# Queries and keys of the second mixer by seven products instead of eight, and other places and times for weight sums of the gates

### Which function is being tuned?

```python
mod = silu(cvec) @ w_mod_l + b_mod_l                 # 1024 -> 6 * 1024, for two vectors (latent, context)
sh1, sc1, g1, sh2, sc2, g2 = split(mod, 6)
h = x * (1 + sc1) + sh1
qa, ka, va, qb, kb, vb, qc, kc, vc = split(h @ w_in_l, offsets)
# mixer A on qa, ka, va; neighbourhood attention B on qb, kb, vb; grouped-query attention C on qc, kc, vc
ga, gb, gc = split(sigmoid(h @ w_gate_l + b_gate_l), 3)
y = (ga * (oa @ w_br_l[0]) + gb * (ob @ w_br_l[1]) + gc * (oc @ w_br_l[2])) @ w_o_l
# then a layer norm, a routed mixture of experts and a second layer norm
```

### What was edited?

Chunks 3 and 4 are computed by the same seven products as the gates, in four pairs of blocks of 128 channels. GpSimd makes the weight sums of each pair (`sum_turned`), ScalarE copies the first and the accumulated product, VectorE adds the other five into the queries and keys (`add_turned`). VectorE's passes over `w_mod` are cut into single ones: seven go between the merges of the first mixer, up to five behind the additions of each pair, and the rest follow. The first eight pieces have an accumulator of their own, summed by TensorE behind the second pair; the second sum stays behind chunk 5's fourth unit. In the gates, the late weight sum is written to the piece's first quarter instead of over the cross sum, after the first product instead of the second; the next pair's first sums then start after the fifth product instead of the sixth.

```diff
-MOD_ORDER = ((2, 6, 0), (0, 0, 8))
-MOD_SUMS = ((4, 1), (5, 3))
+MOD_ORDER = ((4, 4, 0), (0, 0, 8))
+MOD_SUMS = ((3, 3), (5, 3))
+FIRST_SUMMED = 1
+PASSES = ((1, 1, 1, 1, 1), (1, 1, 1, 1, 0), (1, 1, 1, 1, 1), (1, 1, 1, 1, 1))
...
-PROJECT_SLOTS = (0, 1, 2, 3, 4, 5) + 3 * (2, 3) + (0, 1) + 4 * (2, 3)
+PROJECT_SLOTS = (0, 1, 2, 3, 2, 3, 4, 5, 2, 3, 2, 3, 0, 1) + 4 * (2, 3)
...
+TURNED_BANKS = (2, 3, 2, 4, 5, 0, 1)
...
+        first_acc = [area(5632, 2048), area(8704, 2048)]
...
+                    def sum_turned(q):
+                        for i in turned_pieces(layer, q):
+                            pool.wait_ge(full[slot_of(layer, i)], 16 * loads_by(layer, i))
+                        if q >= 2:
+                            pool.wait_ge(pe_acc, turned_no(q - 2, HIGH_HIGH))
+                        (a11, a12), (a21, a22) = turned_weights(layer, q)
+                        both, cross, far = turned_sums[q % 2]
+                        ch.step(nc.gpsimd.tensor_tensor(both, a21, a22, ALU.add), g_turn)
+                        ch.step(nc.gpsimd.tensor_tensor(cross, both, a11, ALU.subtract), g_turn)
+                        ch.step(nc.gpsimd.tensor_tensor(a21, a11, a21, ALU.subtract), g_turn)
+                        ch.step(nc.gpsimd.tensor_tensor(far, a12, cross, ALU.subtract), g_turn)
...
+                            sum_turned(0)
+                            pool.wait_ge(pe_gate, gate_no(0, PAIRS - 1, LATE))
+                            pool.wait_ge(v_anorm, NT)
+                            sum_turned(1)
                             for g in range(LAT):
                                 masked_bias(0, g)
                             load_bias(1)
+                            for q in range(TILE_PAIRS, TURNED_PAIRS):
+                                sum_turned(q)
...
+                    def turned_pair(q):
...
+                            elif o == CROSS:
+                                if q:
+                                    pe.wait_ge(v_turn, turned_adds(q - 1, CROSS))
+                                pe.wait_ge(g_turn, SUMS * q + 2)
+                                weights, tokens = cross, lambda k: token_row(layer, 0, 1, k)
...
+                            for k in range(STEPS):
+                                last = mm(ps[:, TURNED_BANKS[o], 0:320], weights[:, k, :], tokens(k), k == 0 and o != HIGH_LOW, k == STEPS - 1,
+                                          frees=k < STEPS - 1, skip_group_check=o in (LOW_LOW, HIGH_LOW))
+                            last.then_inc(pe_acc, 1)
...
+                            if turned(c):
+                                for q in range(TILE_PAIRS * (c - 3), TILE_PAIRS * (c - 2)):
+                                    turned_pair(q)
+                                    if q == FIRST_SUMMED:
+                                        sum_partials(1 + (layer == 0), first_acc)
+                                used(2)
+                                continue
...
                                 if k == 0:
                                     pe.wait_ge(v_part, adds_by(br, p, DOWN))
                                     pe.wait_ge(g_sum, SUMS * (PAIRS * br + p) + 4)
-                                weights, tokens = cross_sum[:, k, :], hT[:, 4 + k, 320:640]
+                                weights, tokens = w[:, k, 0:128], hT[:, 4 + k, 320:640]
...
-                            modulation_partials()
+                            for q in range(TURNED_PAIRS):
+                                for o, n in zip((CROSS, DOWN, ACROSS, LATE, HIGH_HIGH), PASSES[q]):
+                                    add_turned(q, o)
+                                    partials(n)
+                            partials(4 * KB)
                             gate_sums(1, 0)
...
                         if br or p:
-                            dve.wait_ge(pe_gate, gate_no(br, p, LOW_LOW) - SEVEN + LATE)
+                            dve.wait_ge(pe_gate, gate_no(br, p, LOW_LOW) - SEVEN + ACROSS)
...
-                        dve.wait_ge(pe_gate, gate_no(br, p, CROSS))
-                        ch.step(V_.tensor_tensor(cross_sum[:], w[:, high, 0:128], cross_sum[:], ALU.subtract), g_sum)
+                        dve.wait_ge(pe_gate, gate_no(br, p, LOW_LOW))
+                        ch.step(V_.tensor_tensor(w[:, low, 0:128], w[:, high, 0:128], cross_sum[:], ALU.subtract), g_sum)
...
+                    def add_turned(q, o):
+                        dve.wait_ge(pe_acc, turned_no(q, o))
+                        if o == CROSS:
+                            dve.wait_ge(a_copy, AU.index(PU.index((1, 3, 0))) + 2 * q + 1)
+                        got = ps[:, TURNED_BANKS[o], 0:320]
+                        _, second, third_, fourth = turned_quarters(q)
+                        scale = HD ** -0.5 if q < TILE_PAIRS else 1.0
+                        for out, acc, sign in {CROSS: ((fourth, fourth, 1.0),), DOWN: ((third_, fourth, 1.0),),
+                                               ACROSS: ((second, fourth, 1.0), (fourth, third_, 1.0)), LATE: ((second, second, 1.0),),
+                                               HIGH_HIGH: ((third_, third_, -1.0),)}[o]:
+                            ch.step(V_.scalar_tensor_tensor(out, got, sign * scale, acc, ALU.mult, ALU.add), v_turn)
...
                             if br == 0:
                                 ch.step(V_.scalar_tensor_tensor(g, g, 1.0, src, ALU.add, ALU.mult), v_z)
+                                if m < KB - 1:
+                                    partials(1)
```

More of the change, by code:

```diff
@@ L322, in turned @@
     return c in (3, 4)
+TILE_PAIRS = 2
+TURNED_PAIRS = 4
+TURNED_BANKS = (2, 3, 2, 4, 5, 0, 1)
 def units(c):
-    return 8 if turned(c) else NT
+    return 2 * TILE_PAIRS if turned(c) else NT
 def lat(i):
@@ L435, in build_kernel @@
         part_sum = area(26624, 512).rearrange("p (k n) -> p k n", k=4)
+        first_acc = [area(5632, 2048), area(8704, 2048)]
         cross_sum = sb("cross_sum", [128, 4, 128])
+        turned_sums = [[a.rearrange("p (k n) -> p k n", k=4) for a in (area(13824, 512), area(14336, 512), area(17664, 512))],
+                       [cross_sum[:], tmpA.rearrange("p (k n) -> p k n", k=4), tmpB.rearrange("p (k n) -> p k n", k=4)]]
         cexp = area(18176, KB * 32).rearrange("p (k n) -> p k n", k=KB)
@@ L595, in build_kernel @@
         v_order, pe_ht, a_ht = sem("expert_order_ready"), sem("expert_hidden_transposed"), sem("expert_hiddenT_kept")
-        v_sum, g_gated = sem("outputs_summed"), sem("outputs_gated")
+        v_turn, g_turn = sem("turned_products_added"), sem("turned_weights_summed")
         v_gain, g_x = sem("gain_applied"), sem("offset_added")
@@ L636, in upto @@
                     if a > b:
-                        if SEVEN * b + CROSS + 1 > n:
+                        if SEVEN * b + LOW_LOW + 1 > n:
                             return
@@ L641, in upto @@
                     else:
-                        if a == PAIRS or (a and SEVEN * (a - 1) + LATE + 1 > n):
+                        if a == PAIRS or (a and SEVEN * (a - 1) + ACROSS + 1 > n):
                             return
@@ L645, in upto, with turned_pieces, pieces_index, turned_weights @@
                         done[0] += 1
+        def turned_pieces(layer, q):
+            return [pieces_index(layer, ("in", 3 + q // TILE_PAIRS, h)) for h in range(2)]
+        def pieces_index(layer, what):
+            return STREAM[layer].index((layer, what))
+        def turned_weights(layer, q):
+            b = 2 * (q % TILE_PAIRS)
+            tiles = [slot_at(slot_of(layer, i)).rearrange("p (k n) -> p k n", k=4) for i in turned_pieces(layer, q)]
+            return [[w[:, :, 128 * m:128 * m + 128] for w in tiles] for m in (b, b + 1)]
+        def turned_quarters(q):
+            b, both = 2 * (q % TILE_PAIRS), (QT, KT)[q // TILE_PAIRS]
+            return (both[:, b, early], both[:, b, late], both[:, b + 1, early], both[:, b + 1, late])
+        def turned_no(q, o):
+            return PU.index((1, 3, 0)) + SEVEN * q + o + 1
+        def turned_adds(q, o):
+            return ADDS * q + (0, 1, 1, 2, 4, 5, 6)[o]
+        def acc_no(i):
+            return i + 1 + (SEVEN * TURNED_PAIRS - 2 * units(3) if PU[i][1] >= 5 and PU[i][0] else 0)
         class Chain:
@@ L1101, in _ @@
                                     token_sum(1, j)
-                            i = PU.index((br, c, CTX))
+                            i = PU.index((br, c, 0 if turned(c) else CTX))
                             typ = CHUNK_TYPE[c]
                             if typ == "k" and turned(c):
-                                pool.wait_ge(a_copy, AU.index(PU.index((br, c, units(c) - 1))) + 1)
+                                pool.wait_ge(v_turn, turned_adds(TURNED_PAIRS - 1, HIGH_HIGH))
                                 pool.dma_start(OUT["bk"][layer].rearrange("p (b t) -> p b t", b=4), KT[:, :, LTOK:TOK]).then_inc(new_k_out, 16)
@@ L1237, in mod_piece, with sum_partials @@
                             n_mod[0] += 1
```

(101 more changed lines are left out.)

### Where does the old version spend its time?

How to read it: one execution, slowest core, us unless ns; L and a number is a source line. 1 busy time by engine, 2 the same in 40 slices (tenths; PEclk the granted TensorE clock), 3 DMA queues, 4 the chain that set the end, 5 groups by cost and what they waited for, 6 DMA issues and landing times. The chain is left out here.

```text
span 2134.3 us, 25339 instructions
## 1 busy us (share of the span) xinstructions
PE 2007.2 (94%) x9546; PEld 1173.9 (55%) x9546; DVE 1292.1 (61%) x2031; ACT 513.9 (24%) x1007; POOL 238.2 (11%) x250
## 2 busy tenths in 40 slices
PE   7999999999999999699899999999999999979995
PEld 3457766566467754344244676656755676434432
DVE  2747747675456665756444574776744665866664
ACT  2114401143124400122130342003402342002221
POOL 1000020421110000100120002031101000010003
PEclk9999999999999999899999999999999999989998
DMA  7631046411120061689781111552111105238996
GB/s 284 243 118 40 21 143 222 138 55 44 40 82 21 33 279 79 247 341 362 257 278 48 64 41 64 195 185 87 48 57 46 43 21 221 105 133 322 385 350 199
DMA packets 62682, 317.00 MB, mean 149 GB/s; under 512 B 14824, under 2 KB 15280, under 8 KB 34272
## 3 DMA queue, kind: packets, MB, share of 16 engines
q1 hardware_dynamic: 32688, 232.41, 28.9%
q0 software_dynamic: 13136, 53.64, 7.7%
q10 hardware_dynamic: 16736, 29.32, 3.8%
HBM read 286.70 MB, written 27.07 MB: 147 GB/s over the span
## 5 line engine op out<-in xcount | busy, mean ns | idle before, releaser
L1217 PE MATMUL ps<-ring,hT 128*128 128x512 f32 (+1 forms) x960 | 388.4, 560 | 4.0 <-DVE hT L2190 2.0
L1217 PE MATMUL ps<-ring,zT 128*128 128x512 f32 (+2 forms) x992 | 317.5, 600 | 2.0 <-ACT zT L2093 2.0
L1217 PE MATMUL ps<-R,ring 128*128 128x512 f32 (+2 forms) x1024 | 292.3, 437 | 6.3 <-DVE zT L2522 3.5
L1217 PEld LDWEIGHTS ps<-ring,hT 128*128 128x128 f32 x960 | 179.4, 191 | 187.4 <-issue 176.7
L1217 PE MATMUL ps<-hT,ring 128*128 128x320 f32 x896 | 260.5, 436 | 0.0
L1217 PEld LDWEIGHTS ps<-R,ring 128*128 128x128 f32 x1024 | 161.9, 191 | 118.0 <-issue 92.8
L1217 PEld LDWEIGHTS ps<-ring,zT 128*128 128x128 f32 (+2 forms) x992 | 121.5, 156 | 149.0 <-issue 146.4
L1217 PEld LDWEIGHTS ps<-hT,ring 128*128 128x128 f32 x896 | 164.8, 190 | 65.2 <-issue 2.6
L2370 DVE SCALAR_TENSOR_TENSOR R<-ring,cs,R 128x2048 f32<-128x2048 f32 x70 | 173.3, 2476 | 8.3 <-DMA ring<-in_wall 5.5
L2025 ACT COPY R<-ps 128x512 f32<-128x512 f32 (+2 forms) x170 | 96.1, 565 | 271.3 <-PE ps L1506 253.8
L1445 PE MATMUL ps<-R 64*128 64x128 f32 (+2 forms) x992 | 123.2, 374 | 5.7 <-ACT R L1896 2.5
(11 more groups left out here) (335 smaller groups left out, 2460.8 us busy)
## 6 DMA issues: line engine op xcount, KB each, us to landing
ring<-in_wall SPq DMA_DIRECT2D x188, 1024.0 KB, 6.0
hT<-in_wall SPq DMA_DIRECT2D x20, 1024.0 KB, 8.9
y_all<-R ACTq DMA_DIRECT2D x27, 512.0 KB, 6.9
R<-in_wall SPq DMA_DIRECT2D x10, 1024.0 KB, 9.0
R<-in_rows POOLq DMA_DIRECT2D x2, 4096.0 KB, 17.9
R<-mrows POOLq DMA_DIRECT2D x16, 512.0 KB, 21.5
R<-in_x ACTq DMA_DIRECT2D x10, 512.0 KB, 8.9
h_rows<-R ACTq DMA_DIRECT2D x10, 512.0 KB, 2.6
```

Of the source, the lines that this page charges most:

```text
L1217: ins = nc.tensor.matmul(out, w, m, start=start, stop=stop, **kw)
```

### How long did it take before?

| what | value |
|---|---|
| time, median of 3 executions (least to greatest) | 2136.37 us (2136.27 to 2140.67) |
| the profiled execution's own time | 2136.38 us |
| span of the profiled execution | 2134.3 us |
| TensorE matmuls busy | 2007.2 us, 94% of the span |
| VectorE busy | 1292.1 us, 61% |
| ScalarE busy | 513.9 us, 24% |
| GpSimd busy | 238.2 us, 11% |
| VectorE's passes over `w_mod` (L2370) | 70 of 2,476 ns, 173.3 us |
| granted TensorE clock, mean | 0.984 |

### What was expected?

TensorE was taken to bound the kernel where the change acts. Savings of 17.2 + 1 us, less stalls of 6 to 14 us taken as 9, left about 9 us saved: 2127 us, range 2119 to 2136.

### Did it help?

Change in run time: +0.44%.

The kernel became slower: 2146.06 us (median of 10 executions, 2139.12 to 2149.77) against 2135.84 us before (10 executions, 2132.72 to 2140.67). The ratio is 1.0044, with a 95% interval of 1.0033 to 1.0055.

A forecast was written before the change was run, and what follows sets the result against it.

The forecast's parts named there:

- Seven products instead of eight blocks save 8.6 us a layer, all on the path: Start of each layer's second mixer: two chunks take 112 TensorE steps instead of 128, 8.6 us less a layer, 17.2 in both.
- The first summation waits 3 to 5 us: Behind the second pair: TensorE is ready at 331.5 us, VectorE's passes and additions end at 334 to 337, stalling each layer.
- 3.17 had been forecast for some: VectorE's passes before the first summation: some take 3.17 us while GpSimd adds weights beside them.
- The second summation finds VectorE about even, 0 to 3 us: VectorE's next passes wait for a piece queued behind the next chunk's two, costing TensorE another 0 to 3 us.
- Sum of the waits: 6 to 14 us, taken as 9: TensorE's stalls at the summations, subtracted from the 17.2 + 1 us gained: 6 to 14 us, taken as 9.
- The gates' earlier sums give back 1 us: In the gate pairs, earlier sums give back about 1 us, as TensorE's waits for them were short.
- The strongest way to the other side: Passes, additions and GpSimd's port contention make VectorE the whole stage's limit: 10 us waits a layer, about 2140 us; slower: 0.06.
- the forecast had scaled 1.8 from a longer sum: GpSimd's weight sums take 1.8 us each, by the 1,280-wide one of 4.43 us, and come ahead of their products.

### Why the forecast failed

The forecast was 2127 us (2119 to 2136), faster; measured were 2146.06 us, slower by 0.44%. The main cause of the outcome: in each layer TensorE waited about 9 us for VectorE's passes over the modulation weights, at the two summations, and ran slowly behind these waits for about 4 us more, where the seven products save 8.6 us.

- *Seven products instead of eight blocks save 8.6 us a layer, all on the path.* Right. With half of the passes' columns left out, the changed kernel took 2119.75 us, and the stretch from the first turned product to the end of chunk 5 was 8.5 us shorter in each layer than before the change; the kernel before with the same lighter passes took 2135.91 us, as without. (128 steps at 0.54 us are 69.1 us and not the 68.7 that the forecast wrote; the difference of 8.6 holds.)
- *The first summation waits 3 to 5 us.* The mechanism was right, the size at the edge: 5.13 us in both layers. Beside GpSimd's weight sums the passes took 2.71 to 3.07 us instead of 2.35, where 3.17 had been forecast for some.
- *The second summation finds VectorE about even, 0 to 3 us.* Mis-sized: 3.78 and 4.09 us. The first wait and the slow summation behind it delay TensorE, and with it the freeing of the slots, the next chunk's pieces and the modulation piece queued behind them: VectorE could begin on that piece 50.5 us after the first turned product, and 43.4 us after it with the lighter passes, where no summation waits. VectorE stood idle for 8.62 us for TensorE and 5.47 us for the piece. Of the 10.3 us by which its last pass was later than before the change, about 4.6 are the later start of the second half's passes, 5.8 the eleven additions between them, and 2.6 slower passes beside GpSimd's token sums; 3.0 us of waits for pieces went away. With two pieces loaded ahead of that chunk, and two passes made while VectorE had stood idle, the second wait was gone in both layers and the kernel took 2130.39 us, 0.9978 of the time before. Moving the first summation behind the third pair instead took the first wait away but made the second 8.42 us, 2138.29 us in all: the waits can't be added up singly, since one chain on VectorE sets both.
- *Sum of the waits: 6 to 14 us, taken as 9.* This step failed. The forecast's own terms, 3 to 5 and 0 to 3 us a layer, make 6 to 16 us for both layers, and 9 is below their middle of 11. Measured were 8.91 and 9.22 us, 18.1 in all, which alone eat the 17.2 us saved.
- *What was left out: the clock.* This failed too: a wait was priced by its length alone, and what follows it at nothing. Behind the first wait the summation ran at a granted clock of 0.50 and took 3.58 us instead of 1.85. By the starts of rows, against 1.85 for a summation, 2.15 for a product and 6.97 for a unit of chunk 5, the slow rows cost 1.73 + 0.95 + 1.10 + 0.55 = 4.33 us in the first layer and 1.72 + 0.41 + 1.58 = 3.71 in the second. With matmuls that nobody reads put into the waits the clock stayed at 1.00, and the kernel took 2137.72 us. The Trainium skill, "TensorE: Matmul & The Clock Gate", in "What's actually happening", says that the engine's recent activity decides whether the gate grants all pulses or half of them; the trace agrees, with 0.50 behind the wait and 1.00 where the wait was filled.
- The account closes: 8.91 + 4.33 - 8.6 = 4.6 us in the first layer, where the stretch grew by 4.66, and 9.22 + 3.71 - 8.6 = 4.3 in the second, where it grew by 4.33.
- *The gates' earlier sums give back 1 us.* Not decided: alone in the kernel before, this part took 0.9999 of the time (0.9988 to 1.0009), which allows 1 us as well as none.
- *The strongest way to the other side: VectorE limits the stage and each layer waits 10 us, 2140 us.* Waits of that size did come, 9 us a layer, and slower had too small a chance at 0.06. But VectorE wasn't the limit of the whole stage: it stood idle for 14 us between the two halves of its passes. The price was low as well: 20 us of waits against 18.2 saved make 2138 us by the forecast's own terms, and the slow clock behind the waits, 8.0 us in both layers, was not in it.

### What carries over to other kernels?

When the engine that sets the end gets faster, work out anew when each of its feeders is done: here VectorE's passes ended 8 us before TensorE needed them, and an end 10 us later was enough to turn that round, by new additions, a later start and slower passes. Price a wait of TensorE by its length and by the slow matmuls behind it; here 9 us of waits cost 13. Where a side engine's chain is late, look first for its idle time: loading two pieces earlier and passing over them at once (2130.39 us) was worth more than moving the summation that waited (2138.29 us).

### What was not expected of the hardware?

GpSimd's weight sums and VectorE's passes slow each other strongly, and it is the later one that pays. Sums of one size, 512 columns, after the change, then what VectorE ran beside them:

```profile
273.46 1.27 POOL L1113 TENSOR_TENSOR R<-R,ring 128x512 f32<-128x512 f32 x1
274.81 2.16 POOL L1114 TENSOR_TENSOR ring<-ring 128x512 f32<-128x512 f32 x1
...
316.06 1.26 POOL L1112 TENSOR_TENSOR R<-ring 128x512 f32<-128x512 f32 x1 [14.33 <-PE ps L1277]
317.39 3.20 POOL L1113 TENSOR_TENSOR R<-R,ring 128x512 f32<-128x512 f32 x1
...
337.23 1.27 POOL L1114 TENSOR_TENSOR ring<-ring 128x512 f32<-128x512 f32 x1
```

```profile
273.69 0.82 DVE L2666 SCALAR_TENSOR_TENSOR zT<-zT,ps 128x640 f32<-128x640 f32 x1 [4.02 <-PE ps L1277]
274.55 1.29 DVE L2492 TENSOR_SCALAR R<-ring,cs 128x2048 f32<-128x2048 f32 x1
...
316.39 3.07 DVE L2494 SCALAR_TENSOR_TENSOR R<-ring,cs,R 128x2048 f32<-128x2048 f32 x1
```

A sum takes 1.27 us with VectorE idle (337.23). The one at 316.06 began 0.33 us ahead of the pass and took 1.26, and the pass 3.07 us instead of 2.35; the one at 317.39 began inside the pass and took 3.20, where the forecast had scaled 1.8 from a longer sum. The sums still came in time: TensorE waited for none. The Trainium skill, "SBUF — State Buffer", in "Who interferes with whom", says that a VectorE instruction with two inputs in SBUF contends with a GpSimd instruction that reads SBUF, and that one with at most one such input, outside the two-port modes, doesn't. The trace agrees for the passes, which read a piece and an accumulator, and for the merges, which read one input from SBUF and one from PSUM: the sum at 273.46 ran beside a merge (273.69 to 274.51) and took 1.27. The first pass of each vector reads one input from SBUF too (L2492), but the sum at 274.81, beside such a pass, took 2.16 us; no run shows whether that pass was in a two-port mode.

The clock doesn't always fall at the same point of a wait. TensorE idle in the first layer, in two parts of the first wait and the end of the second (the clock is the third figure from the right):

```profile
330.94:333.00 2.06, 0.00 (x1) 0.00 (x0) 2.03 (x2) 0.00 (x0) 1.88 (x1) 1.00 0.00 0
333.00:336.07 3.07, 0.00 (x0) 0.00 (x0) 3.00 (x3) 0.00 (x0) 2.99 (x2) 0.76 0.00 0
...
399.00:402.16 3.16, 0.00 (x1) 0.01 (x1) 3.10 (x1) 0.06 (x1) 3.08 (x2) 1.00 0.00 0
```

In the first wait it fell before the wait was over, and the summation ran at 0.50 throughout. In the second it was still granted in full to the end, and 0.62 on average in the summation that followed. With the waits filled with matmuls whose results nobody reads the clock stayed at 1.00, and the kernel took 2137.72 instead of 2146.06 us.
